# One matmul issued as two halves in the third iteration of five up products

### What does this kernel compute?

```python
def _swiglu(h, wg, wu, wd):
    return (jax.nn.silu(h @ wg) * (h @ wu)) @ wd
```

### Which lines change?

In the 256-token up products, the first unit of iteration 2 has one matmul (output tile 0, contraction tile 1, high by high) that is issued as two: token columns 0 to 127, then 128 to 255, with the same weights. The two write the same PSUM columns as the one did. For this, iteration 2 of TensorE is taken out of its loop and stands ahead of it as straight code; the loop then runs from 3 to 10. `tokens == SEQ` with `evac == "swiglu"` holds for the five 256-token up products; in all other products the set is empty.

```diff
--- before.py
+++ after.py
@@ -92,6 +92,7 @@
 
         self.norm_after = more.get("norm_after", False)
         self.widths = more.get("widths", (UCOLS, UCOLS))
+        self.two_parts = {(2, 0)} if evac == "swiglu" and tokens == SEQ else more.get("two_parts", set())
 
     def order(self, it):
 
@@ -1191,6 +1192,15 @@
             if begun(evacuated):
                 pe.wait_ge(read[pair], evacuated)
 
+        def in_two_parts(g, it, u):
+
+            return isinstance(it, int) and (it, u) in g.two_parts
+
+        def pe_two_parts(pe, out, weights, moving):
+
+            for part in (slice(0, P), slice(P, SEQ)):
+                pe.matmul(out[:, part], weights, moving[:, part], start=False, stop=False, skip_group_check=True)
+
         def pe_block(pe, g, it, u, pair, b, k0, k, first, last, half=None):
 
             slot, cols = u % RING, weight_cols(g, it, u, k, b)
@@ -1202,7 +1212,10 @@
             check = {"skip_group_check": True} if g.more.get("packed") or half is not None else {}
             if half is not None:
                 out, hi, lo = [x[:, token_half(half)] for x in (out, hi, lo)]
-            pe.matmul(out, w_hi[:, slot, cols], hi, start=first, stop=False, **check)
+            if (b, k) == (0, 1) and in_two_parts(g, it, u):
+                pe_two_parts(pe, out, w_hi[:, slot, cols], hi)
+            else:
+                pe.matmul(out, w_hi[:, slot, cols], hi, start=first, stop=False, **check)
             pe.matmul(out, w_hi[:, slot, cols], lo, start=False, stop=False, **check)
             return pe.matmul(out, w_lo[:, slot, cols], hi, start=False, stop=last, **check)
 
@@ -1437,7 +1450,10 @@
             turn(0)
             if g.k_major and g.n > 1:
                 turn(1)
-                loop(pe, g, 2, g.n, turn)
+                peeled = 2 if in_two_parts(g, 2, 0) else 1
+                if peeled == 2:
+                    turn(2)
+                loop(pe, g, peeled + 1, g.n, turn)
             else:
                 loop(pe, g, 1, g.n, turn)
```

### What did one profiled run look like?

The page is one execution under the profiler, slowest core; times in us unless marked ns, Lnnn a source line. Parts: engine busy times, 40 slices in busy tenths (PEclk is TensorE's granted clock), DMA queues, the critical chain, the costliest instruction groups (busy, mean ns, idle before and its releaser), DMA issues. The chain is left out here.

```text
span 2758.6 us, 45423 instructions
## 1 busy us (share of the span) xinstructions
PE 2689.8 (98%) x18884; PEld 2461.6 (89%) x18884; DVE 1690.9 (61%) x2116; ACT 1143.3 (41%) x1464; POOL 0.9 (0%) x13
## 2 busy tenths in 40 slices
PE   7999999999999999999999999999999999999998
PEld 5878899878889888899998999999889999998998
DVE  5774655776325753444456655766876676587764
ACT  5222234522224222235245544544654454455542
POOL 0000000000000000000000000000000000000000
PEclk9999999999999999999999999999999999999999
DMA  8663632465223653544222566575536656552553
GB/s 271 206 183 120 186 117 62 155 186 178 93 93 113 202 190 117 181 139 130 85 92 94 177 192 190 171 220 178 154 88 203 194 166 189 183 162 84 168 179 126
DMA packets 377437, 428.86 MB, mean 155 GB/s; under 512 B 14016, under 2 KB 359488, under 8 KB 377152
## 3 DMA queue, kind: packets, MB, share of 16 engines
q1 hardware_dynamic: 376416, 424.79, 50.1%
q10 hardware_dynamic: 864, 1.80, 0.2%
HBM read 425.49 MB, written 1.05 MB: 155 GB/s over the span
## 5 line engine op out<-in xcount | busy, mean ns | idle before, releaser
L748 DVE TENSOR_TENSOR w_lo<-raw,w_hi 128x1024 fp32r<-128x1024 f32 (+1 forms) x672 | 799.5, 1198 | 807.7 <-ACT w_hi L739 800.2
L739 ACT ACTIVATE w_hi<-raw 128x1024 fp32r<-128x1024 f32 (+1 forms) x672 | 691.0, 1036 | 1021.9 <-PE ps L1207 840.7
L1205 PE MATMUL ps<-u_hi,w_hi 128*128 128x256 f32 (+1 forms) x3168 | 1001.6, 316 | 10.1 <-DVE tmp L1149 4.6
L1207 PE MATMUL ps<-u_hi,w_lo 128*128 128x256 f32 (+1 forms) x3168 | 995.4, 314 | 0.0
L1206 PE MATMUL ps<-u_lo,w_hi 128*128 128x256 f32 (+1 forms) x3168 | 995.4, 314 | 0.0
L1205 PEld LDWEIGHTS ps<-u_hi,w_hi 128*128 128x128 f32 x3168 | 598.0, 189 | 61.8 <-issue 15.8
L1206 PEld LDWEIGHTS ps<-u_lo,w_hi 128*128 128x128 f32 x3168 | 595.4, 188 | 39.6
L1207 PEld LDWEIGHTS ps<-u_hi,w_lo 128*128 128x128 f32 x3168 | 594.8, 188 | 40.2
L1205 PE MATMUL ps<-g_hi,w_hi 128*128 128x256 f32 (+1 forms) x1276 | 399.1, 313 | 0.0
L1207 PE MATMUL ps<-g_hi,w_lo 128*128 128x256 f32 (+1 forms) x1276 | 398.7, 312 | 0.0
L1206 PE MATMUL ps<-g_lo,w_hi 128*128 128x256 f32 (+1 forms) x1276 | 398.7, 312 | 0.0
(11 more groups left out here) (298 smaller groups left out, 2803.1 us busy)
## 6 DMA issues: line engine op xcount, KB each, us to landing
raw<-in_ffn_w_in SPq DMA_DIRECT2D x176, 512.0 KB, 4.4
raw<-in_w_mod SPq DMA_DIRECT2D x128, 512.0 KB, 4.4
raw<-in_ff_w_gate SPq DMA_DIRECT2D x88, 512.0 KB, 4.4
raw<-in_ff_w_up SPq DMA_DIRECT2D x88, 512.0 KB, 4.3
raw<-in_ffn_w_out SPq DMA_DIRECT2D x64, 512.0 KB, 3.4
raw<-in_ff_w_down SPq DMA_DIRECT2D x64, 512.0 KB, 3.4
raw<-in_ret_w_in SPq DMA_DIRECT2D x48, 512.0 KB, 3.6
raw<-in_w_in SPq DMA_DIRECT2D x36, 512.0 KB, 3.8
```

What stands on the lines that cost most here:

```text
L739: act.activation(w_hi[:, slot, unit_at(g, cols, it, u)], raw[:, raw_slot, 0:cols], ACT.Copy).then_inc(hi_ready, 1)
L748: dve.tensor_tensor(w_lo[:, slot, at], raw[:, raw_slot, 0:cols], w_hi[:, slot, at].bitcast(f32), ALU.subtract).then_inc(lo_ready, 1)
L1205: pe.matmul(out, w_hi[:, slot, cols], hi, start=first, stop=False, **check)
L1207: return pe.matmul(out, w_lo[:, slot, cols], hi, start=False, stop=last, **check)
```

### How fast was the old version?

| what | value |
|---|---|
| time, median of 3 runs (lowest to highest) | 2761.91 us (2754.78 to 2762.66) |
| profiled execution: span | 2758.6 us |
| TensorE matmul busy | 2689.8 us, 98%, 18884 instructions |
| TensorE weight load busy | 2461.6 us, 89%, 18884 instructions |
| VectorE busy | 1690.9 us, 61% |
| ScalarE busy | 1143.3 us, 41% |
| DMA | 428.86 MB, mean 155 GB/s |

### What was expected?

The prediction took TensorE, busy 98% of the span, to bound the kernel. 2761.9 us, minus 12.0 for two slow feed-forwards, plus 0.6 for added matmuls, gave about 2750 us, range 2741 to 2771.

### What happened to the run time?

Change in run time: -0.37%.

The changed kernel took 2751.36 us (median of 7 executions, 2742.93 to 2755.84); the kernel before, run beside it, took 2759.93 us (median of 7, 2754.78 to 2762.66). The ratio is 0.9963, 95% interval 0.9947 to 0.9980: faster by 0.37%, with 8.6 us between the two medians.

What follows compares the result with a forecast made beforehand.

Steps and rivals of the forecast that it cites:

- the spacing of TensorE's matmuls is what counts: In the 256-token feed-forwards TensorE hardly waits; matmul starts come every 113 or 118 ns for the same work, and a spacing lasts.
- a split in a running stream turns 118 into 113: In the up products, each split was expected to act as an earlier step of 0.15 us did and leave 113 ns.
- taking the iteration out of its loop moves nothing: In the up products, peeling one turn of the loop was to move nothing, since no gap stands at the turns.
- each split is 0.1 us of cost: Five added matmuls and their weight loads in the up products cost at most a spacing each, 0.6 us in all.
- both slow feed-forwards would be mended: The two feed-forwards at 118 ns gain 4% from the third iteration on, 6.1 and 5.9 us.
- each split matmul is a small disturbance inside a full stream, behind the last wait of the up product: Where the splits stand in the up products; from this the prediction expected them to leave 113 ns.
- The forecast of 12.0 us minus 0.6: Whole kernel: 12.0 us gained in the two slow feed-forwards, less 0.6 us for five added matmuls and their weight loads.
- the slow ones are a fixed two: Of five feed-forwards, two, about 2256 to 2424 and 2580 to 2744 us, ran at 118 ns; the gain was counted on these.

Runs made afterwards that it cites:

- run 915: Not a run's label: a stream had run 915 matmuls at 118 ns. That kernel, one split per 256-token down product, nothing peeled: 2751.75 us, 0.9972 of the kernel before.

### Why was the prediction right, and where a step of it missed?

The main cause of the gain is the split and not the code moved for it. The changed kernel took 0.9963 of the time before (0.9947 to 0.9980) and, repeated, 0.9974 (0.9953 to 0.9996); with the iteration taken out of its loop but no matmul split it took 1.0002 (0.9978 to 1.0025). What the split does was seen in other places than the one that the change gives it: it ends the slower of two spacings of TensorE's matmuls. In the profiled pair 6.04 of the 9.0 us are one stream of 1392 matmuls that ran at 118 ns a matmul before and at 113 after.

The time forecast was 2750 us and the measured one 2751.36. That they are so close is in part luck: the forecast took 11.4 us off 2761.9, and the medians measured differ by 8.6, from 2759.93.

**That the spacing of TensorE's matmuls is what counts** was right. The same 256-column matmuls start every 113 or every 118 ns, at full granted clock (2.4 GHz) on both sides, and a stream of 1392 of them keeps what it has unless a split comes. In the two profiled executions the fifth feed-forward went from 118 to 113 and its stream from 164.05 to 158.01 us: 6.04 us. The forecast for it was 5.9, from a stream taken as 152 us long; that for the fourth was 6.1, from 156 us, and that stream too is 164 us long. The Trainium skill ("TensorE: Matmul & The Clock Gate", section "Back-to-back issue gap") gives N / 2.4 + 2.5 ns for an isolated gap between matmuls at the high clock, by which 256 columns are an estimate of 109 ns. Both spacings measured in these streams lie above it, by 4% and by 8%.

**That a split in a running stream turns 118 into 113** was right, and it was shown by moving the split. With the split 48 matmuls further on, one feed-forward ran at 118 up to the split and at 113.3 behind it, with no wait and no change of clock there, and the kernel took 0.9955 of the time before (0.9935 to 0.9975). With the split in the down product and nothing peeled, a stream that had run 915 matmuls at 118 went to 113 at the split. With four splits in the iteration, the second one did it. That makes three of three; and no split inside a stream that ran at 113, in any of the traces, brought it to 118.

**That taking the iteration out of its loop moves nothing** was right: alone it took 1.0002 of the time before (0.9978 to 1.0025).

**That each split is 0.1 us of cost** was right: it lengthens the stream by 0.11 us, 0.6 us in all five.

**That both slow feed-forwards would be mended** was wrong. The step that failed is "each split matmul is a small disturbance inside a full stream, behind the last wait of the up product": in four of the five it stands only three matmuls behind the wait that opens iteration 2, where the spacing isn't always settled. (Behind such a wait with no split near it, one stream made four steps of some 0.12 us before it ran at 0.113.) In the changed kernel's two traces, and at the first split of the kernel with four of them in iteration 2, the fourth feed-forward ran on at 118 behind such a split: 3 of 12 cases. The forecast of 12.0 us minus 0.6 for two of them became one, 6.0 us, in the profiled pair. The clock made up for a part: the execution before lost 3.1 us in the last mixer, where its granted clock stood at the lower level (1.2 GHz) for a good half of 12 us, and the one after did not. The forecast had no such term.

**That the slow ones are a fixed two** was also assumed, and is wrong. A second execution of the kernel before had the third and fourth at 118, and one of the kernel with the iteration peeled and no split had none. The fourth was slow in six of all eight traces, so the draw is not even; why is open. What the split changes is how often an execution pays. By an estimate from the traces a stream at 118 costs 6.2 us more than one at 113 (1391 steps of 4.4 ns). With that taken off their spans for each slow stream, the two traces of the kernel before come to 2746.2 and 2746.1 us, those of the changed kernel to 2743.4 and 2745.6, and the peeled one, which had no slow stream, has a span of 2745.6. Of 17 executions of the changed kernel none took more than 2755.84 us, of 35 of the kernel before 19 did, up to 2775.97. The lowest are 2742.92 and 2744.95. So the change hardly makes the best case faster; it makes the longer ones rarer.

What stays open: why a stream keeps a spacing, and why a split ends the longer one and not the shorter. Neither is in these records. Nor do the traces show what the split right behind the wait does, and that is where four of the change's five splits stand: 3 of 12 such streams ran at 118, against 6 of 20 behind the same waits where no split stood near. In the fourth feed-forward it is 3 of 3 against 3 of 5, in the second, third and fifth together 0 of 9 against 3 of 15. These counts are too small to tell a split that helps there from chance, so that the fifth feed-forward of the profiled pair ran at 113 because of the split is not shown. That the change as it stands does something rests on the times. Nor is it settled whether the dips of the clock have to do with the split: the stretch around the last mixer took 40.9 us in all three traces without a split, 39.5 in one with a split and 37.8 in four with one, but two of these four had a dip as long in the mixer of the layer ahead.

### What carries over to other kernels?

Where TensorE has no waits left, measure the distance between matmul starts over long stretches: the same instructions can run at two spacings 4% apart at full clock, and busy shares and waits hide it. One matmul issued as two halves well inside a long stream costs 0.11 us and ended the slower spacing each time it met it, in three cases of three; right behind a wait, 3 of 12 streams were left at the slower one. So the better place to try is some 48 matmuls into the stream. There the effect itself was seen, though the times don't separate the two places (0.9955 of the time before, against 0.9963 and 0.9974). Judge such a change by many executions and by their spread, since one trace of the kernel before can be as fast as the best of the changed one.

### What did the runs show of the hardware that was not expected?

- A stream of 128 x 128 by 256-column fp32r matmuls has two lasting spacings, 113.3 and 117.8 ns, at a granted clock of 1.00. A stream at 118 kept it for 1392 matmuls, across the change from up to down product.
- Two matmuls of 128 columns cost more than one of 256, but little: from the start of the matmul ahead of a split to that of the second full one behind it are 0.46 us, where the unsplit stream needs 0.35.
- Which spacing follows a wait differs from execution to execution of the same program: the fourth and fifth feed-forward in one trace of the kernel before, the third and fourth in the other. The fourth had 118 in six of eight traces of six kernels.
- In the mixers the granted clock dips in some executions (0.72 to 0.92 over 12 us), behind the same work (18 matmuls in 5 us, 3.51 us busy) behind which it stayed at 1.00 in another. The dip in the last mixer cost 3.1 us; dips were seen with the change and without.
